# A fused mixer layer on eight cores: identity additions as a stage of their own, separate slots for odd and even tiles, new order of the first loads

**Trace summary.** The page is one execution under the profiler, slowest core; times in us unless marked ns, Lnnn a source line. Parts: engine busy times, 40 slices in busy tenths (PEclk is TensorE's granted clock), DMA queues, the critical chain, the costliest instruction groups (busy, mean ns, idle before and its releaser), DMA issues.

```text
span 2041.6 us, 66457 instructions; the slowest of 8 cores (2009.4 to 2041.6 us)
## 1 busy us (share of the span) xinstructions
PE 1753.6 (86%) x22332; PEld 1353.8 (66%) x22397; DVE 1717.2 (84%) x3859; ACT 1096.4 (54%) x2353; POOL 1103.5 (54%) x1881
## 2 busy tenths in 40 slices
PE   1258899999999999999999999999999999999973
PEld 1246677777777677777776677777777777777651
DVE  2357899999899899999999899998899999999872
ACT  1134456655565556655565556655566555665531
POOL 1025555566655665556655655556655556555641
PEclk9579999999999999999999999999999999999986
DMA  8951222121221222121222222212222122221112
GB/s 170 176 146 43 63 64 56 51 64 44 64 64 45 62 64 64 47 61 44 63 64 51 62 64 64 51 56 53 54 64 55 53 64 64 64 48 39 43 43 68
DMA packets 40813, 131.57 MB, mean 64 GB/s; under 512 B 4640, under 2 KB 10144, under 8 KB 40480
## 3 DMA queue, kind: packets, MB, share of 16 engines
q1 hardware_dynamic: 31120, 93.24, 15.2%
q0 software_dynamic: 9360, 34.08, 10.4%
HBM read 91.52 MB, written 35.79 MB: 62 GB/s over the span
## 4 chain that ended last, share of the span: by engine, by line
PE 39%; DVE 25%; issue 18%; ACT 6%; POOL 5%; DMA 5%; DVEq 1%; SPq 0%; POOLq 0%; ACTq 0%
PE ps_pP L541 25%; DMA sb_xres<-w_in 4%; DVE sb_accq L931 3%; DVE sb_tm L986 3%; DVE sb_acc L948 3%; DVE sb_rv L1017 2%; PE ps_pT L643 2%; DVE sb_xres L1078 2%; DVE sb_qm L983 2%; PE ps_pL L628 2%; POOL sb_GTs L1199 2%; ACT sb_ov L847 2%; POOL sb_GTi L1194 1%; DVE sb_ssk L964 1%; ACT sb_pq L832 1%
## 5 line engine op out<-in xcount | busy, mean ns | idle before, releaser
L541 PE MATMUL ps_pP<-sb_hT,sb_w_in_bf 128*128 128x256 bf16 (+1 forms) x8448 | 1002.1, 274 | 73.9 <-DVE sb_w_in_bf L887 49.5
L541 PEld LDWEIGHTS ps_pP<-sb_hT,sb_w_in_bf 128*128 128x128 bf16 x8448 | 798.7, 99 | 197.3 <-issue 95.1
L931 DVE SCALAR_TENSOR_TENSOR sb_accq<-sb_pre,sb_prm,sb_accq 128x256 f32<-128x256 f32 (+1 forms) x1188 | 511.9, 497 | 8.8 <-POOL sb_accq L1137 5.1
L1137 POOL TENSOR_SCALAR sb_accq<-sb_pre,sb_prm 128x256 f32<-128x256 f32 (+1 forms) x396 | 192.0, 496 | 248.4 <-ACT sb_pre L791 248.2
L860 ACT ACTIVATE sb_yt<-ps_pO 128x512 f32<-128x512 f32 x65 | 38.9, 598 | 356.9 <-PE ps_pO L739 356.9
L791 ACT COPY sb_pre<-ps_pP 128x512 f32<-128x512 f32 (+1 forms) x198 | 114.8, 580 | 144.0 <-PE ps_pP L541 143.7
L832 ACT CAST sb_pq<-ps_pL 128x512 bf16<-128x512 f32 (+1 forms) x325 | 177.4, 546 | 8.4 <-PE ps_pL L633 2.9
L948 DVE SCALAR_TENSOR_TENSOR sb_acc<-sb_ua,sb_prm,sb_acc 128x256 f32<-128x256 f32 (+1 forms) x264 | 159.7, 665 | 1.8 <-POOL sb_acc L1152 0.7
L1005 DVE TENSOR_TENSOR sb_tm<-ps_pT,sb_tm 128x256 bf16<-128x256 f32 x260 | 109.2, 420 | 47.6 <-PE ps_pT L643 45.0
L798 ACT ACTIVATE sb_qkvT<-sb_accq 128x512 bf16<-128x512 f32 (+1 forms) x198 | 124.0, 626 | 40.4 <-DVE sb_accq L931 39.4
L643 PE MATMUL ps_pT<-sb_tm,sb_pq 64*64 64x64 bf16 x2600 | 99.1, 195 | 51.0 <-DVE sb_xres L1078 46.1
(11 more groups left out here) (176 smaller groups left out, 3648.6 us busy)
## 6 DMA issues: line engine op xcount, KB each, us to landing
sb_xt<-xp SPq DMA_DIRECT2D x32, 1024.0 KB, 5.1
sb_xres<-xp POOLq DMA_DIRECT2D x64, 512.0 KB, 5.6
yp<-sb_xres SPq DMA_DIRECT2D x64, 512.0 KB, 2.6
sb_xres<-w_in SPq DMA_DIRECT2D x22, 512.0 KB, 8.2
sb_yt<-w_in SPq DMA_DIRECT2D x10, 512.0 KB, 8.3
sb_xres<-w_out SPq DMA_DIRECT2D x5, 512.0 KB, 7.0
sb_yt<-w_out SPq DMA_DIRECT2D x3, 512.0 KB, 5.5
sb_xres<-sg SPq DMA_DIRECT2D x4, 256.0 KB, 4.8
```

The lines of the kernel that those rows point to most:

```text
L541: ins = e.matmul(bank(kind, b, k)[:, hf * nt(b):(hf + 1) * nt(b)], lhsT=w_in_bf[:, kk, c * 128:(c + 1) * 128], rhs=hT[b % 2][:, kk, 0:nt(b ...
L931: e.scalar_tensor_tensor(out=av[:, c], in0=pv[:, c, :, j:j + ln], scalar=cqw_t[:, c0 + c, j:j + 1], in1=av[:, c], op0=ALU.mult, op1=ALU.ad ...
L1137: e.tensor_scalar(out=av[:, c], in0=pv[:, c, :, 0:ln], scalar1=cqw_t[:, c0 + c, 0:1], scalar2=0.0, op0=ALU.mult, op1=ALU.add).then_inc(s[" ...
```

**Timings so far.**

- time, median of 3 runs: 2041.54 us (2040.75 to 2042.75)
- the profiled execution: 2043.16 us, its slowest core's span 2041.6 us
- spans of the 8 cores: 2009.4 to 2041.6 us
- busy, share of the span: PE 86%, PE weight load 66%, VectorE (DVE) 84%, ScalarE (ACT) 54%, GpSimd (POOL) 54%
- chain that ended last: PE 39%, DVE 25%, issue 18%, ACT 6%, POOL 5%, DMA 5%
- DMA: 131.57 MB; 170, 176 and 146 GB/s in the first three of 40 slices, 64 GB/s on average

**Task.**

```
h = rmsnorm(x, ln_pre)
b_a, c_a, x_a, z_a, qkv, z_g, a_dec, b_beta = split(h @ w_in)        # w_in 1024 x 4104
y_a = b_a * causal_dwconv(c_a * x_a, conv_a_w) * silu(z_a)
q, k, v = split(silu(causal_dwconv(qkv, conv_qkv_w)));  q, k = l2norm(q), l2norm(k)
g = -exp(a_log) * softplus(a_dec + dt_bias);  beta = sigmoid(b_beta)
...
a_mat = where(strict, (k*beta) @ k.T * decay, 0)
t_mat = triangular_solve(a_mat, eye, lower=True, unit_diagonal=True)
u = t_mat @ (v * beta);   w = t_mat @ (k*beta * exp(gb))
v_new = u - w @ s;   o = (q*exp(gb)) @ s + (q @ k.T * decay) @ v_new
s = s * exp(g_last) + kdec.T @ v_new
...
y_g = rmsnorm(o, gdn_norm_w) * silu(z_g)
y = x + rmsnorm(concat(y_a, y_g) @ w_out, ln_post)                   # w_out 1024 x 1024
```

**Modification.**

- The two identity additions (`t0`) leave the stage `q0` and get places of their own, so that other instructions of VectorE can stand between them and the multiplication that they wait for.
- The stages of the inverse and of the recurrent part have two tables of slots, one for even and one for odd tiles, and all slots and ranks are new. The amount of work is the same.
- SyncE issues the norm and convolution parameters, the rows of block 0, the identity and masks, the small weights, and then three pieces of `w_in` and the other constants; the norm weights of the output (`ln_post`) come with the last piece of `w_out`. Before, the rows of block 0 and three pieces of `w_in` came ahead of the constants.
- The conversions of the weights have listed slots: 25 of 40 lie ahead of slot 0 (before, 16), the last one at 62.8 (before, 50). The first ones lie ahead of block 0's own preparation.

```diff
--- before.py
+++ after.py
@@ -48,8 +48,12 @@
 
 SLOTS = 19
 
-PAIRS = {"q": [-0.25, 3.25, 5.75, 11.5, 17.75, 19.75], "g": [8, 8.75], "z": [10.25, 12.75], "c": [23.75, 27],
-         "x": [26.5, 32.75], "b": [30.75, 48.5]}
+LOAD = {
+        "wc": (-90.55, -90.1, -84.35, -82.3, -81.7, -72.7, -69.8, -62.4, -62.25, -59.95, -59.65, -58.35, -58.25, -53.75, -41.85, -29.85, -26.25, -24.7, -23.95, -17.6, -14.75, -5.05, -4.75, -3.3, -0.9, 0.05, 10.8, 11.15, 11.75, 20.55, 23.45, 25.9, 32.3, 38.75, 41.8, 44.55, 45.05, 52, 54.3, 62.8)}
+FIRST = {"s0": (58.25, 0), "sbs": (67.25, 2), "s3x": (83.75, 0), "osx": (80.5, 7), "so": (61.5, 0)}
+
+PAIRS = {"q": [0, 2.25, 5.5, 11.75, 18.5, 19.75], "g": [10.25, 10.75], "z": [7.5, 14.25], "c": [24.25, 28],
+         "x": [26.25, 32], "b": [31.5, 50.25]}
 
 CHUNK = {"q": [20, 22, 24, 26, 16, 18], "g": [28, 30], "z": [12, 14], "c": [4, 6], "x": [8, 10], "b": [0, 2]}
 
@@ -57,27 +61,39 @@
 
 WBLK = [2, 3, 1, 0]
 
-TOKENS = {"xsq": (3, 4.25, 1), "hb": (13.75, 3.75, 1), "xt": (14.25, 3.75, 7), "hT": (17.5, 2.5, 6),
-          "gu": (29, 4, 2), "dec": (34.25, 3.25, 0), "dexp": (34, 3.25, 3), "xrs": (6.75, 3, 0), "ab": (20.75, 3, 3),
-          "abe": (23, 3, 4), "gexp": (27.25, 0.25, 5), "gg": (28.5, 3.5, 1), "tiny": (29.25, 0, 5),
-          "egx": (29.25, 3.5, 0)}
+TOKENS = {"xsq": (-6.5, 0.5, 3), "hb": (12.25, 3.75, 8), "xt": (15.75, 3, 8), "hT": (17.25, 2.25, 5),
+          "gu": (28.5, 3.75, 8), "dec": (32.75, 3, 7), "dexp": (34.75, 3.25, 4), "xrs": (-5, 8.25, 4),
+          "ab": (23.5, 2, 3), "abe": (22.75, 4.25, 7), "gexp": (26.25, 4, 7), "gg": (27.5, 0, 6),
+          "tiny": (30, 12.75, 6), "egx": (30.75, 4.25, 2)}
 SINGLE = ("xrs", "ab", "abe", "gexp", "gg", "tiny", "egx")
 
-AFTER = {"mm1": (0, 9), "ev": (1.25, 6), "hin": (-4.5, 2), "tap": (2.25, 1), "conv0": (4.75, 6), "conv1": (5, 4),
-         "silu": (6.75, 8), "xtap": (0, 3), "xconv": (3.75, 4), "mixa": (4.5, 2), "uh": (35.75, 8), "tq": (18.5, 7)}
+AFTER = {"mm1": (0.25, 3), "ev": (0.75, 8), "hin": (-0.5, 8), "tap": (1.25, 0), "conv0": (3.5, 3), "conv1": (4, 7),
+         "silu": (6.25, 0), "xtap": (1, 0), "xconv": (4.75, 1), "mixa": (3.25, 4), "uh": (47.5, 3), "tq": (27, 3)}
 
 START = 47
-INVERSE = {"qsq": (-6, 6), "kv": (0.75, 2), "ksq": (2.5, 7), "nrm": (2.5, 4), "gtn": (2.5, 5), "kk": (0.25, 3),
-           "gts": (4.25, 4), "kd": (5.25, 5), "vs": (6, 0), "q0": (7, 0), "kq": (6.75, 3), "q0t": (6.75, 3),
-           "p0": (6.75, 4), "attn": (7.25, 7), "fa": (16.75, 2), "mg": (20.5, 6), "mge": (22.25, 2),
-           "mx": (23.75, 2), "mxe": (24.25, 2)}
-LEVEL = {"lv": (8.25, 10, 13.25, 15, 16.25, 19), "lve": (9.5, 11.75, 14.25, 16.25, 18.75, 20.5)}
-
-RECUR = {"s1k": (24, 6), "r": (30.25, 4), "s1q": (31.75, 6), "ov": (33.25, 3), "s2": (31.25, 8), "z": (32.25, 4),
-         "s3": (34, 5), "os": (35.25, 7), "sbf": (36, 5), "osq": (38, 4), "osr": (38.5, 7), "ff": (37.5, 3),
-         "fin": (41.75, 8), "mix": (42.75, 1), "out0": (43, 2), "out1": (45.25, 0), "ysq0": (43, 3),
-         "ysq1": (46.5, 4), "yss": (47.25, 8), "yrs": (48.5, 7), "yn": (49.25, 5), "yadd": (53.5, 2),
-         "yst": (58.5, 7)}
+INVERSE = {"qsq": (-8.5, 6), "kv": (0.75, 2), "ksq": (-0.15, 4), "nrm": (3.25, 2), "gtn": (3.35, 8), "kk": (1.1, 7),
+           "gts": (4.3, 1), "kd": (5.6, 6), "vs": (5.55, 6), "q0": (5.95, 3), "kq": (10.25, 1), "t0": (7.15, 7),
+           "q0t": (8.65, 1), "p0": (8.5, 2), "attn": (13.8, 2), "fa": (18.35, 7), "mg": (24.1, 0), "mge": (23.45, 2),
+           "mx": (25.85, 7), "mxe": (24, 2)}
+
+INVERSE1 = {"qsq": (-7, 6), "kv": (-0.3, 5), "ksq": (2.15, 7), "nrm": (4.65, 2), "gtn": (3.1, 8), "kk": (4, 7),
+            "gts": (4.55, 3), "kd": (7.1, 6), "vs": (7.2, 6), "q0": (6.75, 3), "kq": (9.5, 5), "t0": (6.76, 2),
+            "q0t": (7.75, 1), "p0": (7.1, 8), "attn": (10.45, 2), "fa": (14.1, 7), "mg": (24.75, 0),
+            "mge": (22.9, 2), "mx": (26.5, 5), "mxe": (26.65, 4)}
+LEVEL = {"lv": (9.75, 10.25, 15, 17.25, 20.25, 22.75), "lve": (9, 11.5, 14.25, 16.5, 21, 22.25)}
+
+LEVEL1 = {"lv": (9, 10.5, 12.5, 15.75, 18.5, 23.25), "lve": (9.25, 12, 13, 15, 17.25, 24)}
+
+RECUR = {"s1k": (25.15, 0), "r": (24.5, 1), "s1q": (31.3, 3), "ov": (31.25, 4), "s2": (27.25, 2), "z": (28.6, 5),
+         "s3": (32.1, 4), "os": (33.5, 6), "sbf": (32.65, 5), "osq": (36, 7), "osr": (36.5, 0), "ff": (40.65, 4),
+         "fin": (43.45, 7), "mix": (43.15, 6), "out0": (45.05, 8), "out1": (46.05, 6), "ysq0": (43.1, 2),
+         "ysq1": (46.5, 4), "yss": (45.75, 5), "yrs": (48.6, 7), "yn": (48.2, 5), "yadd": (49.3, 4), "yst": (48.3, 2)}
+
+RECUR1 = {"s1k": (28.25, 5), "r": (29.15, 1), "s1q": (31.25, 3), "ov": (32.15, 4), "s2": (33.4, 6), "z": (33.9, 1),
+          "s3": (35.3, 6), "os": (34.4, 3), "sbf": (33.25, 1), "osq": (36.75, 7), "osr": (37.7, 4), "ff": (38.35, 4),
+          "fin": (42, 8), "mix": (42.75, 6), "out0": (44.5, 0), "out1": (45.25, 6), "ysq0": (44.85, 5),
+          "ysq1": (44.9, 4), "yss": (45.75, 5), "yrs": (43.9, 7), "yn": (49.35, 7), "yadd": (55.25, 0),
+          "yst": (40.15, 4)}
 
 
 def ntile(b):
@@ -99,21 +115,16 @@
     def add(slot, rank, stage, i, x=0):
         out.append((slot, rank, len(out), stage, i, x))
 
-    for i in range(40):
-        at = -9 + i / 2 if i < 16 else 2 + (i - 16) if i < 24 else 12 + 1.3 * (i - 24) if i < 32 else 36 + 2 * (i - 32)
+    for i, at in enumerate(LOAD["wc"]):
         add(at, 9, "wc", i)
         if i + 3 < 40:
             add(at, 9.1, "wl", i + 3)
-    for i in range(3):
-        add(-100, 1, "wl", i)
-    add(51, 0, "s0", 0)
-    add(60, 8, "sbs", 0)
-    add(84, 1, "s3x", 0)
-    add(85, 1, "osx", 0)
-    add(86, 8, "so", 0)
+    for stage, (slot, rank) in FIRST.items():
+        add(slot, rank, stage, 0)
     for b in range(nb):
         p0 = 2 * SLOTS * (b - 1)
-        add(p0 - 2 * SLOTS + 19 if b else -101, 0, "xload", b)
+        if b:
+            add(p0 - 2 * SLOTS + 19, 0, "xload", b)
         for stage, (slot, step, rank) in TOKENS.items():
             if stage in SINGLE:
                 add(p0 + slot, rank, stage, b)
@@ -144,12 +155,12 @@
         after(0, "tq", "tq", 0)
     for t in range(2 * nb - 1):
         a = SLOTS * t + START
-        for stage, (slot, rank) in INVERSE.items():
+        for stage, (slot, rank) in (INVERSE1 if t % 2 else INVERSE).items():
             add(a + slot, rank, stage, t)
         for v in range(1, NLEV + 1):
-            add(a + LEVEL["lv"][v - 1], 2, "lv", t, v)
-            add(a + LEVEL["lve"][v - 1], 2, "lve", t, v)
-        for stage, (slot, rank) in RECUR.items():
+            for stage, slots in (LEVEL1 if t % 2 else LEVEL).items():
+                add(a + slots[v - 1], 2, stage, t, v)
+        for stage, (slot, rank) in (RECUR1 if t % 2 else RECUR).items():
             late = 7 if t == 0 and stage in ("yadd", "yst") else 0
             if stage[:-1] in ("out", "ysq"):
                 add(a + slot, rank, stage[:-1], t, int(stage[-1]))
@@ -462,6 +473,16 @@
         def _(e):
             w = Once(e)
             e.dma_start(out=prm[:], in_=prm_d).then_inc(s["d_small"], 16)
+            e.dma_start(out=xt[:, 0:1, :], in_=x_rows(0).rearrange("(j p) d -> p j d", p=128)).then_inc(s["d_x"], 16)
+            e.dma_start(out=gU[0][:].rearrange("p h i -> p (h i)")[:, 0:384],
+                        in_=cst_d[:, C_ID:C_TOT]).then_inc(s["d_raw"], 16)
+            e.dma_start(out=wab[:], in_=w_ab).then_inc(s["d_ab"], 16)
+            for i in range(3):
+                src, _, _ = wpiece(i)
+                e.dma_start(out=wstage(i), in_=src).then_inc(s["d_w%d" % (i % 3)], 16)
+            e.dma_start(out=cst[:], in_=cst_d[:, 0:C_KEEP]).then_inc(s["d_cst"], 16)
+            e.dma_start(out=hist_s[:], in_=ccq).then_inc(s["d_cq"], 16)
+            e.dma_start(out=ha_s[:], in_=cca).then_inc(s["d_ca"], 16)
             for st, i, x in order:
                 t, b = i, i
                 if st == "xload":
@@ -472,13 +493,7 @@
                     src, _, _ = wpiece(i)
                     w.wait_ge(s["wcv"], max(i - 2, 0))
                     e.dma_start(out=wstage(i), in_=src).then_inc(s["d_w%d" % (i % 3)], 16)
-                    if i == 2:
-                        e.dma_start(out=cst[:], in_=cst_d[:, 0:C_KEEP]).then_inc(s["d_cst"], 16)
-                        e.dma_start(out=gU[0][:].rearrange("p h i -> p (h i)")[:, 0:384],
-                                    in_=cst_d[:, C_ID:C_TOT]).then_inc(s["d_raw"], 16)
-                        e.dma_start(out=wab[:], in_=w_ab).then_inc(s["d_ab"], 16)
-                        e.dma_start(out=hist_s[:], in_=ccq).then_inc(s["d_cq"], 16)
-                        e.dma_start(out=ha_s[:], in_=cca).then_inc(s["d_ca"], 16)
+                    if i == 39:
                         e.dma_start(out=lnpost_bc[:], in_=ln_post.partition_broadcast(128)).then_inc(s["d_lnpost"], 16)
                 elif st == "tq" and (b == 0 or ends(b)):
                     w.wait_ge(s["hout"], 6 * b + 6)
@@ -981,6 +996,7 @@
```

(1 more changed line is left out.)

**After the run.** New time over old: 0.9494, so faster.

The kernel after takes 1938.36 us (median of 4 runs, 1937.59 to 1940.56), 5.1% less: the ratio to the kernel before is 0.9494, 95% interval 0.9479 to 0.9509. The profiled execution's slowest core has a span of 1936.0 us (before 2041.6 us).

A forecast was written before the change was run, and what follows sets the result against it. The prediction took no engine alone as the bound, but DVE work and queue gaps in 57.2 us blocks. It put 16 to 22 us on 32 blocks and 3 us on the start, about 22 us together: 2019 us, between 1988 and 2048.

The forecast's parts named there:

- No engine alone sets the time; what counts is VectorE's work and the gaps, times 32 blocks: Steady part: in a 57.2 us block PE is busy 53.0 us, DVE 51.7 us; each idles 4 to 6 us.
- The additions cost 4.1 us per block and could cost 1.1 us; half of the 3.0 us is regained: Four identity additions per block on DVE: mean near 1020 ns, 283 ns at best; half of the 3.0 us excess regained.
- The named suspect: Likely cause of the slow identity additions, not shown by the rows: POOL, busy 34 of 57 us, works in SBUF simultaneously.
- A third to a half of that passes through, 0.5 to 0.7 us of period: Steady block: share of the regained addition time reaching a period PE limits nearly as much; 16 to 22 us in 32 blocks.
- A stage of its own moves the additions away from GpSimd: Identity additions: a separate stage can avoid POOL's work and takes a wait of some 0.1 us off DVE.
- The other slots: Steady part: how well the new order closes the 4 to 6 us gaps counts; no separate amount in the sum.
- The start, 3 us: Earlier weight conversions and 0.5 MB of norm weights moved gain about 5 us; block 0 held up gives part back.
- The risk of more contention: DVE's convolutions more often beside POOL's work, or another PE wait per tile: 0.5 us per block, 2058 us; slower 0.18.

**Why the prediction was right in direction and far too small.**

The forecast was 2019 us, 22 us of gain, with a range of 1988 to 2048 us; the kernel took 1938.36 us, 104 us less than before. The direction held, the range did not.

**The main cause.** The gain is in the steady part: between the first and the last update of the prompt state the kernel needs 90.6 us less (1690.7 instead of 1781.3 us, 2.9 us for each of 31.5 blocks); the start gives 15.4 us and the end takes 0.4 us. Between 404 and 1804 us TensorE's waits fell from 4.2 to 1.2 us per block, with its own work unchanged at 53 us. What brings this is the new placing of all stages, and most of it lies in one place: from TensorE's transposition of a tile's output to VectorE's last write of that tile, for which TensorE waits, the odd tile of each block takes 12.2 us instead of 14.4 us, and the even one 10.9 instead of 11.1 us. These are about 2.4 of the 2.9 us. In that stretch GpSimd's large products (gU and mixA, 128x512 elements, 1.0 and 1.3 us each) mostly no longer run beside the VectorE steps that read two operands from SBUF: the additions went from 1006 to 284 ns on average and the four-step convolution from 678 to 579 ns, together 3.7 us per block, while the 36 other convolution steps (501 to 521 ns) took 0.7 us back.

That the block's time follows this stretch after the change is shown: with three reductions put ahead of the additions of every tile, 3.7 us more VectorE work per block and 1.0 us more contention, the two stretches grew by 4.6 us, the block by 4.6 us, and the kernel took 2086.76 us, 148 us more. That the order round the odd tile's additions is a large part of the gain is shown too: with three slots of the odd tiles put back (GpSimd's square root ahead of GTs, the decay product that VectorE's multiplication waits for, and the scaling of k and v ahead of that multiplication) the odd tile's stretch went back to 13.9 us, the block grew by 1.4 us and the kernel took 1983.96 us. It works only with the rest of the placing, as the same order put into the old kernel made it slower (2073.29 us).

**Step by step.**

- *No engine alone sets the time; what counts is VectorE's work and the gaps, times 32 blocks.* Right as a frame. In the kernel before, leaving out about 3.0 us of TensorE's work per block (one of eight matmuls in 28 of 32 projection chunks) brought 0.25 us, and leaving out 2.1 us of VectorE's work (most of 8 convolution steps) brought 0.8 us.
- *The additions cost 4.1 us per block and could cost 1.1 us; half of the 3.0 us is regained.* The price was right, the half was not: nearly all of it was regained (2.9 us), 286 ns at the median. The named suspect, GpSimd at work in SBUF, holds: the two additions took 2.44 us beside gU and mixA, 0.60 us beside a GpSimd operation on 128x4 elements.
- *A third to a half of that passes through, 0.5 to 0.7 us of period.* In the old order this share was about right, though it was a guess: with the additions moved alone VectorE's steps got 1.0 us per block shorter in sum and 0.36 us came through, and of the 2.1 us of work left out 0.8 us did. In the new order it does not hold: of 4.7 us added in the stretch 4.6 us came through. Idle time of an engine is slack only at the place where it lies.
- *A stage of its own moves the additions away from GpSimd.* The part in the diff that I tied the steady gain to was the wrong one. With the additions moved alone in the old order the kernel took 2031.62 us (0.4% less than the 2040.18 us of the kernel before beside it), as convolution steps slid beside mixA. With the additions put back behind the multiplication in the new order it took 1941.31 us, 3 us more than after. The split is worth between 3 and 9 us.
- *The other slots.* This is the step that failed. The forecast named the closing of gaps by the new order as one of the two things that count, and then put it at nothing in the sum, without a reason. The additions moved alone brought 0.36 us per block, all the new slots 2.9 us; so some 2.5 us per block, 79 us in 31.5 blocks, belong to the term that was left out.
- *The start, 3 us.* It gave 15.4 us. The new order of the loads and conversions alone brought the first prompt state update forward by 4.3 us (the kernel with only that took 2037.39 us, 0.28% less, interval 0.10% to 0.46%), in keeping with the 3 us; the other 11 us, by subtraction, come from the new places of the compute stages, which the forecast gave nothing here either.
- *The risk of more contention.* In the kernel after only the 36 convolution steps got a little slower, but the risk is real: with the new order of the odd tile alone in the old placing the kernel took 2073.29 us, 1.3% more than before, with the four-step convolution at 855 ns and TensorE waiting 34.9 instead of 8.9 us for ScalarE's copies of the doubling levels.

That the direction came out as forecast is in good part luck: of the two reasons given for it, the split alone brought 0.4% and the loads alone 0.3%, of 5.1%.

**The page's rule.** The Trainium skill, "SBUF — State Buffer", section "Who interferes with whom", states that a VectorE instruction with two SBUF inputs contends with a GpSimd instruction that reads SBUF, and the page's summary of rules that of such a pair the second one to issue fully blocks until the first finishes. The trace agrees: the first of the two additions, started 10 ns behind gU (1048.77 and 1048.76 us), and the second, which met mixA, took 2.44 us together. The same section states that a VectorE instruction with at most one SBUF input, outside the modes that use both ports, does not contend with GpSimd. The trace agrees: the multiplication that reads one operand from PSUM took 0.69 us from 1047.98 us on, beside a GpSimd step that ran from 1047.85 to 1048.79 us, and 686 ns on average before and 692 ns after.

**What stays open.** Which of the other new slots carries the rest of the steady gain, with the 0.5 us per block outside the two stretches, was not found: no run has new slots of the projection stages with old slots of the tile stages, or one table for both kinds of tiles. That gU and mixA have to be moved together with the odd tile's order is argued from the timelines; no run moved them alone.

**What to carry to other kernels.**

Before pricing a reordering, list the steps of VectorE whose duration varies for one shape (283 to 1402 ns here) and see what GpSimd does beside them; then ask what will stand there instead, since moving the victim alone hands the contention to its neighbour (with the additions moved alone, 2.9 us per block gained on them and 1.9 us lost on the convolutions). A place for large GpSimd products that cost nothing here was beside VectorE work that reads PSUM. The share of idle time says little about what passes through: in a schedule of in-order queues, follow the chain between the waits of the busiest engine. With VectorE idle for about a tenth of the block in both kernels, some 0.4 of a microsecond passed through in the old order and all of it in the new one. And if a change moves every slot, give the new placing a term of its own in the sum, with a wide range, and not nothing.

**What the runs showed of the hardware.**

- GpSimd gets slower too: its first step (tap) of the 36-step convolution had a mean of 496 ns before and of 594 ns after (400 to 1800 us), while VectorE's steps got faster in sum.
- A convolution step of VectorE on 128x16 elements took 233 ns on average where the one of 128x256 took 501 ns; cutting the step to a sixteenth freed about half of its time.
- The square root that GpSimd takes of 128x4 elements occupies it for 1.0 us, and VectorE's two additions beside it took 0.60 us together, their fastest: GpSimd's busy time alone does not tell what it blocks.
